# Two-layer hybrid diffusion step with grouped experts: destinations and order of the last row gathers, and an unrolled step loop on VectorE and ScalarE

**Trace summary.** How to read it: one execution, slowest core, us unless ns; L and a number is a source line. 1 busy time by engine, 2 the same in 40 slices (tenths; PEclk the granted TensorE clock), 3 DMA queues, 4 the chain that set the end, 5 groups by cost and what they waited for, 6 DMA issues and landing times.

```text
span 1070.0 us, 20675 instructions
## 1 busy us (share of the span) xinstructions
PE 1016.7 (95%) x7322; PEld 551.9 (52%) x7323; DVE 622.8 (58%) x1318; ACT 399.8 (37%) x810; POOL 205.9 (19%) x309
## 2 busy tenths in 40 slices
PE   3999999999999889999989999999999988999987
PEld 1566555555544454555456665555654435555442
DVE  0335455656535886666574545576734687776557
ACT  0332224444311126666433222444521114666550
POOL 0124358000000010010152435800000001000021
PEclk9999999999999999999999999999999999999998
DMA  9960005786800569999980000477250068999936
GB/s 349 373 181 1 1 0 205 276 310 248 332 21 38 197 270 408 419 419 417 374 297 6 1 0 1 185 290 284 86 212 20 40 221 357 420 418 417 411 136 252
DMA packets 71619, 237.90 MB, mean 222 GB/s; under 512 B 12192, under 2 KB 27568, under 8 KB 57216
## 3 DMA queue, kind: packets, MB, share of 16 engines
q1 hardware_dynamic: 59600, 195.36, 47.6%
q0 software_dynamic: 6480, 23.60, 6.0%
q10 hardware_dynamic: 5472, 18.12, 4.2%
HBM read 211.53 MB, written 25.53 MB: 222 GB/s over the span
## 4 chain that ended last, share of the span: by engine, by line
PE 81%; DVE 6%; DMA 5%; issue 3%; POOL 1%; SPq 1%; another core or an unknown queue 1%; ACT 1%; DVEq 0%; ACTq 0%; POOLq 0%
PE pair L1084 13%; PE bank L1166 13%; PE pair L801 8%; PE pair L1193 7%; PE pair L816 6%; PE pair L934 5%; PE bank L711 4%; PE pair L833 4%; PE bank L850 4%; PE bank L970 3%; PE bank L949 3%; DMA big<-ada_w 2%; PE pair L1132 2%; PE bank L785 2%; DMA y_rows<-big 1%
## 5 line engine op out<-in xcount | busy, mean ns | idle before, releaser
L1166 PE MATMUL bank<-big,actT 128*32 (+2 forms) x1168 | 178.6, 379 | 4.1 <-DVE big L2291 2.2
L1499 ACT ACTIVATE actT<-big 128x1024 f32 x138 | 144.3, 1055 | 71.7 <-PE bank L1166 27.0
L1166 PE MATMUL bank<-actT 128*32 128x256 f32 x1840 | 164.7, 379 | 0.0
L1084 PE MATMUL pair<-big,actT 128*128 128x512 f32 x320 | 142.7, 598 | 0.0
L1166 PEld LDWEIGHTS bank<-big,actT 128*32 128x32 f32 (+1 forms) x1168 | 98.9, 114 | 82.0 <-issue 23.7
L801 PE MATMUL pair<-big,actT 128*128 128x384 f32 (+1 forms) x320 | 95.1, 453 | 0.2 <-ACT actT L1256 0.2
L1084 PEld LDWEIGHTS pair<-big,actT 128*128 128x128 f32 x320 | 59.0, 190 | 67.8 <-issue 67.6
L1193 PE MATMUL pair<-big 128*32 (+2 forms) x384 | 92.9, 606 | 0.7 <-ACT big L1514 0.4
L2022 DVE TENSOR_REDUCE mx<-pair 128x1 f32<-128x640 f32 x64 | 52.7, 823 | 65.1 <-PE pair L935 65.0
L1166 PEld LDWEIGHTS bank<-actT 128*32 128x32 f32 x1840 | 86.3, 110 | 0.0
L1193 PE MATMUL pair<-actT,big 128*32 128x512 f32 x368 | 85.3, 607 | 0.0
(11 more groups left out here) (303 smaller groups left out, 1627.8 us busy)
## 6 DMA issues: line engine op xcount, KB each, us to landing
big<-ada_w SPq DMA_DIRECT2D x48, 1024.0 KB, 6.3
big<-w_gate SPq DMA_DIRECT2D x32, 1024.0 KB
big<-w_up SPq DMA_DIRECT2D x32, 1024.0 KB
big<-w_down SPq DMA_DIRECT2D x32, 1024.0 KB
y_rows<-big ACTq DMA_DIRECT2D x24, 512.0 KB, 7.5
big<-w_out SPq DMA_DIRECT2D x4, 2048.0 KB, 10.1
big<-mod_rows SPq DMA_DIRECT2D x16, 512.0 KB, 7.0
h_rows<-big ACTq DMA_DIRECT2D x10, 512.0 KB, 2.7
```

Source lines behind the costliest of these rows:

```text
L1084: m = mm(dst, actT[:, k, t * P:(t + 1) * P], vw.wo[n][:, k, :], start=(k == order[0]), stop=(k == order[-1]))
L1166: m = mm(dst[lo:lo + m_, 0:DE], xgT[:, k, lo:lo + m_], weights(c, k % 4 * DE, DE), start=(k == 0), stop=(k == DC - 1), tile_position=(0, l ...
L1499: f(parts[1][i % 3], slot[:, i * PIECE:(i + 1) * PIECE], ACT.Copy).then_inc(w_a, 1)
```

**Starting point.**

| what | before |
|---|---|
| device time, median of 3 (lowest to highest) | 1071.81 us (1069.85 to 1072.05) |
| profiled execution: own time / span of its trace | 1071.81 us / 1070.0 us |
| PE busy | 1016.7 us (95%) |
| DVE busy | 622.8 us (58%) |
| ACT busy | 399.8 us (37%) |
| POOL busy | 205.9 us (19%) |
| chain that ended last | PE 81%; DVE 6%; DMA 5%; issue 3%; another core or an unknown queue 1% |
| instruction queues q8 and q14 | 34 and 33 packets, 0.56 and 0.27 MB |

**Task.**

```
def moe(h, router_w, router_b, w_gate, w_up, w_down):
    ...
    wts = jnp.take_along_axis(scores, idx, axis=-1)
    wts = wts / jnp.sum(wts, axis=-1, keepdims=True)
    gates = jnp.sum(jax.nn.one_hot(idx, N_EXPERTS, dtype=jnp.float32) * wts[..., None], axis=1).astype(h.dtype)
    a = jnp.einsum('td,edf->tef', t, w_gate)
    b = jnp.einsum('td,edf->tef', t, w_up)
    act = jax.nn.silu(a) * b * gates[:, :, None]
    return jnp.einsum('tef,efd->td', act, w_down).reshape(B, L, D)

def trunk_layer(x, cond, p, router_w, router_b, latent_ctx):
    ...
    x = x + gate1 * (jnp.concatenate([pool_out, attn], axis=-1) @ p['w_out'])
    h2 = rms_norm(x, p['norm2_g']) * (1 + scale2) + shift2
    x = x + gate2 * moe(h2, router_w, router_b, p['w_gate'], p['w_up'], p['w_down'])
    return x, ckv, kr
```

**Modification.** The early gathers go to other buffers and wait for other things: the wait for the products of the last step but one before the first of them is gone, and waits for products of the last step (and, in layer 1, for the long finished output of `new_ckv`) stand before the second or third. In layer 0 `row_rs` of tile 0 is queued behind the first of the six late gathers, not ahead of all six. VectorE adds tile 0's one-hot rows before its gathered ones in layer 0; in layer 1 only one of tile 0's two gathered rows is added before the last `yb`. The step loops of VectorE and ScalarE, with run-time indices, become straight code for steps 1 to 8 and one `If` for each of the steps 9 to 17. TensorE keeps its loop.

```diff
@@ early_rows_of
             if l == 0:
-                return at(29696, D) if i == 1 else at(22528 + (i - 2) * D, D)
-            return at(12288 + (i - 1) * D, D)
+                return flat[:, 0:D] if i == 1 else lay[l].comb[i]
+            if i == 1:
+                return at(35840, D)
+            return at((i - 2) * D, D) if i < 6 else at(6144 + (i - 6) * D, D)
@@ ScalarE
-                    act.dma_start(y_rows[bass.ds(n * P, P), :], yb).then_inc(b_st, 16)
+                    act.dma_start(y_rows[n * P:(n + 1) * P, :], yb).then_inc(b_st, 16)
...
-                for n in range(1, NSTEP_MIN - 2):
+                for n in range(1, NSTEP_MIN - 1):
                     part = step(n, part, False)
-                with act.Fori(NSTEP_MIN - 2, n_more) as i:
-                    step(i, part_place(i), False)
+                for n in range(NSTEP_MIN - 1, NSTEP - 1):
+                    with act.If(n_more > n):
+                        step(n, part_place(n), False)
                 step(n_more, part_place(n_more), True)
@@ GpSimd
                 reached(b_t, n_steps)
                 reached(b_st, before * 16)
-                reached(used, used_in(before, 5))
                 pool.wait_ge(e_idx, l + 1)
                 for t in EARLY[l]:
                     for w in range(2):
+                        i = 2 * EARLY[l].index(t) + w
+                        if i == 1 and l + 1 == DEPTH:
+                            pool.wait_ge(keep_out, 16 * DEPTH)
+                        if i == (1 if l == 0 else 2):
+                            reached(used, used_in(n_steps, 3))
+                        if i == 2 and l == 0:
+                            reached(used, used_in(n_steps, 5))
                         rows(early_rows_of(l, t, w), slot_e, t, w)
                 if l + 1 < DEPTH:
-                    row_rs(0, l + 1)
                     reached(b_end, 16)
                     for t in range(len(EARLY[l]), NT):
                         for w in range(2):
                             rows(vw.comb[2 * t + w], slot_i, t, w)
+                            if t == len(EARLY[l]) and w == 0:
+                                row_rs(0, l + 1)
@@ VectorE, start of layer 1
                     evac_low(0)
+                    link(add_last(l - 1, 0))
                     link(add_early(l - 1, 0, 0))
-                    link(add_early(l - 1, 0, 1))
-                    add_last(l - 1, 0).then_inc(c_x, 1)
+                    add_early(l - 1, 0, 1).then_inc(c_x, 1)
                     norm(0)
@@ VectorE, last step of layer 1 and end
                     if last and l + 1 == DEPTH:
                         link(add_early(l, 0, 0))
-                        link(add_early(l, 0, 1))
...
-                for n in range(1, NSTEP_MIN - 2):
+                for n in range(1, NSTEP_MIN - 1):
                     part = step(n, part, False)
-                with ve.Fori(NSTEP_MIN - 2, n_more) as i:
-                    step(i, part_place(i), False)
+                for n in range(NSTEP_MIN - 1, NSTEP - 1):
+                    with ve.If(n_more > n):
+                        step(n, part_place(n), False)
                 step(n_more, part_place(n_more), True)
 
             l = DEPTH - 1
-            link(add_early(l, 1, 0))
             for t in range(NT):
-                if t > 1:
+                if t > 0:
                     link(add_early(l, t, 0))
-                if t > 0 and t not in DIAG[l]:
+                if t not in DIAG[l]:
                     link(add_early(l, t, 1))
                 add_last(l, t).then_inc(c_x, 1)
```

**Estimate beforehand.** TensorE was taken to bound the steps, VectorE and GpSimd to pace two hand-overs. Gains of 3.7 us in layer 1 and 1.5 us in layer 0, 5.2 us off 1071.8, gave 1066.6 us, range 1061 to 1078 us.

**Outcome.** The edit cost 0.69% of the run time.

| | before | after |
|---|---|---|
| device time, median of 4 runs each (lowest to highest) | 1070.83 us (1069.3 to 1072.05) | 1078.28 us (1076.81 to 1080.42) |
| ratio, 95% interval | | 1.0069 (1.0047 to 1.0092): slower |
| span of the profiled execution | 1070.0 us | 1079.4 us |
| instruction packets, q8 / q14 | 34 / 33 | 34 / 42 |

The account below looks back on a forecast made before the run.

Parts of the forecast that it names:

- if the unrolled code has its instructions at hand: Layer 1's last step: condition under which two VectorE waits shrink by about 4.0 plus 3.9, some 7.9 us.
- The sum of gains: 3.7 us in layer 1's last step and 1.5 us in layer 0: 5.2 us off 1071.8.
- the rival: Both layers: some six skipped Ifs on two engines refetch instructions, adding some 7 us per layer, near 1080 us; slower 0.26.
- 2 us of slack: Taken off the skipped Ifs' cost of 1.5 us each, per layer; the prediction doesn't say where it lies.
- The gain at the end of layer 1: Layer 1's last step: 7.9 us less of VectorE waiting, net 5.5 us, of which about 3.7 us was expected.
- the moved add and its wait: Layer 1: tile 0's second add moves behind the last result, about 1.3 us; its first may wait about 1 us.
- two thirds of that: Layer 1's last step: share of the net 5.5 us expected, as some fetching may remain: about 3.7 us.
- The wait that was feared for tile 0's first gathered row: End of layer 1: tile 0's first add may now wait for its gather, about 1 us.
- The stall before: Layer 1's last step, kernel before: VectorE idles 4.93 and 4.50 us, taken for its own instructions arriving late.
- The gain behind layer 0: Behind layer 0: late gathers start one place earlier, tile 1's norm factor comes 1 to 2 us sooner; counted 1.5 us.

Follow-up runs that it names:

- the change with the factor first: The change with tile 0's norm factor queued on GpSimd ahead of the wait for the last store and all six late gathers, still unrolled: 1078.66 us, ratio 1.0065.

**Why the prediction was wrong.**

The forecast was 1066.6 us, faster with a chance of 0.56; measured were 1078.28 us (1070.83 before), just outside the range of 1061 to 1078 us, and the other way. **The main cause is the chain of Ifs that VectorE and ScalarE skip between the last step but one and the last step of each layer.** The kernel before with nothing but this unrolling takes 1079.66 us against 1071.65 us; the change with the loops put back takes 1066.88 us; the change with the chain cut to the steps that these inputs need takes 1065.84 us. What the skipped Ifs wait for, instructions, is read from the traces and was not isolated by a run.

*The step that failed: "if the unrolled code has its instructions at hand".* The sum of gains was made on this condition and put the skipped Ifs at nothing; the case in which it fails was the rival, with about one chance in four (slower: 0.26). It failed in every kernel with the full chain. In layer 0 seven Ifs are skipped, and ScalarE stands for 4.50 us in the middle of them; in layer 1 six are skipped and it stands for 2.40 us behind them. ScalarE's and VectorE's weight copies come late, so TensorE starts the last quarter of layer 0's last gate and up products after 4.96 us of waiting, and then runs most of them at half clock (granted clock 0.50 from 531.2 to 534 us). Against the kernel with the loops put back, the stretch from layer 0's last step to layer 1's first is 9.3 us longer (371.9 and 362.6 us) and layer 1's last step to the end 3.2 us (37.6 and 34.4 us). That instruction loads are what is waited for is read from three things: nothing of another engine ends the hole, it lies between two instructions of the sequencer itself, neither of which waits for anything, and two 8 KB instruction packets fall into each of ScalarE's standstills, at 525.19 and 526.08 us in layer 0 and at 1045.73 and 1046.27 us in layer 1. The Trainium skill, Runtime: NRT & Kernel Launch, section Instruction fetch mechanics, says that a taken branch whose target lies outside the two loaded pages has to wait for a fetch by DMA; the trace agrees, with one standstill of 2.40 or 4.50 us in a chain of jumps most of which cost 0.15 us each. The same section gives this as a reason for unrolling; in this kernel the unrolled copies were what had to be jumped over.

*The rival's price.* The prediction's rival was that each skipped If refetches instructions. It was put as 1.5 us for each, less 2 us of slack, some 7 us a layer; no row of the kernel before shows either number. The outcome was near (1078.28 us against 1080), and that was luck, as the make-up was another: ScalarE has one standstill in the chain, not six short ones. In layer 0, with weights on 83.9% of the DMA engines' time around it, it took 4.50 us; in layer 1, with little but the store of `yb` on about a quarter of their time, 2.40 us. That the load makes the difference is likely, but no run separated it from the place in the chain. Layer 1's part doesn't show against the kernel before: from its last step to the end it takes 37.6 us, 37.8 before, as there the other edits win back what the chain costs. With the unrolling alone it is 37.9 us: TensorE's wait ahead of the turning of the activation, 4.28 us before, is then 1.74 us, but a wait of 2.68 us for ScalarE's weight copy has come ahead of it.

*The gain at the end of layer 1: the size near, the mechanism wrong.* Forecast were 7.9 us in the last step, from unrolled code that has its instructions at hand, less 2.3 us for the moved add and its wait, and two thirds of that, 3.7 us (the rest of 7.9 less 2.3 is 5.6 us, not the 5.5 us of the prediction, which changes nothing). With the loops put back the last step gives 7.0 us and the tail takes back 3.5 us: 1.3 us for the add, 1.06 us of VectorE waiting for gathered rows, 0.34 and 0.55 us for TensorE's products. The net of 3.5 us is near the forecast by luck: it comes without the unrolling, and with the unrolling alone the scaling stays at 20.2 us behind the step's first product, 20.1 us before. It comes from the other edits; in them only two of the ten gathers go out before the last step's products are waited for. The wait that was feared for tile 0's first gathered row is 0.34 us, ahead of a scaling that waits for TensorE anyway. The stall before was put down to VectorE's instructions. More likely they were TensorE's: in the kernel before the one instruction packet between 1038 and 1044 us is a 16 KB one of q8, at 1038.8 us, TensorE's weight loads have a gap from 1039.0 to 1043.7 us, and VectorE has nothing to compute until TensorE reports. With the loops put back such a packet comes at 1039.6 us, and the gap in the weight loads is 1.7 us. No run separated the two engines. About a quarter of the 7.0 us is a clock effect: before, the down products ran partly at 1.2 GHz after TensorE's 4.28 us of idleness (granted clock 0.50 from 1044 to 1048 us) and took 5.55 us, 3.64 us with the loops put back. Another 1.8 us lie between their end and the scaling (1.96 us before, 0.15 us with the loops put back), at full clock; what ended that wait the profile can't name.

*The gain behind layer 0: right, and larger.* Forecast were 1.5 us, for a norm factor of tile 1 that comes 1 to 2 us sooner. With the loops back, the first step of layer 1 follows layer 0's last scaling after 350.3 us, 353.4 us before, so 3.1 us. Tile 1's factor comes 1.3 us sooner behind that scaling (17.0 us, 18.3 before), and the rest is mostly the clock, which the forecast had not counted: TensorE waits 1.44 us ahead of tile 1 and not 2.36 us, and tile 1's products take 9.49 us and not 10.89. In the change as it is, 353.1 us, the gain is gone: the first late gather, which waits for the last store, follows the scaling by 10.4 us and not by 7.8, as the store takes 8.15 us to land and not 5.53. A weight load of 1,152 KB is issued 0.5 us ahead of this store, and 2.3 us behind it with the loops put back; weights take 45.6% and 7.4% of the DMA engines' time between store and gather. No run isolates this.

*The sum without the Ifs.* 5.2 us were forecast; the change less its unrolling brought 4.8 us (1066.88 against 1071.65 us), and with the short chain 5.8 us. One missing condition turned this into a loss of 7.5 us. The two parts don't simply add up: the unrolling costs 8.0 us on the kernel before (1079.66 against 1071.65 us) and 11.4 us on the other edits (1078.28 against 1066.88 us).

*What stays open.* The profiled execution after has 1.7 us more in the steps of layer 1 and 1.2 us more in those of layer 0 than before. In layer 0 the change with the loops put back takes as long as the change (136.3 us) and the change with the factor first does not (135.3 us), so this part follows none of the edits. In layer 1 it is an idle 2.24 us of TensorE at 914.7 us, 0.5 us after an instruction packet of q8. The change with the factor first has the same idle 2.24 us (149.6 us in these steps); the kernel with the unrolling alone (147.0 us) and the change with the loops put back (147.9 us) don't have it. No run isolates it.

**What to carry to other kernels.**

Before a loop with a run-time count is unrolled into a chain of Ifs, count what is skipped and see what waits behind it. Here most skipped Ifs cost 0.15 us, but each chain of six or seven had one standstill, 2.40 us in layer 1 and 4.50 us in layer 0, and it fell right in front of the work that every engine was waiting for. The loop that falls through into the last step had no such standstill; if it must be unrolled, keep the bodies that are seldom needed few: with one skipped If in layer 0 and none in layer 1 nothing was lost. When a change mixes edits, put each one back alone: here the other edits were worth 5 us together, and the unrolling cost 11 us on top of them. And when a gain comes, see which edit brings it: the shorter last step of layer 1, forecast for the unrolled code, came with the loops in place.

**What the runs showed of the hardware.**

- The standstill repeats: in the three kernels with the full chain (the change, the change with the factor first, the kernel before with the loops unrolled) ScalarE's sequencer stood 4.50, 4.56 and 4.58 us among the skipped Ifs of layer 0 and 2.40, 2.38 and 2.40 us behind those of layer 1, with two 8 KB instruction packets in each standstill. ScalarE's gap in layer 0's last step was 7.67, 7.71 and 7.72 us, 3.45 us with one If skipped, and 2.41 and 2.72 us with loops.
- Instruction packets come in two sizes, 16 KB on q8 (34 of them) and 8 KB on q14; the unrolled code for two engines raised only q14, from 33 to 42. The Trainium skill, Runtime: NRT & Kernel Launch, section Instruction fetch mechanics, says that the instruction memory is refilled in 16 KiB blocks; on q14 the trace shows 8 KB packets (5 packets, 0.04 MB), and whether two of them make up one such block no run shows.
- An earlier input can cost as much as it brings. With tile 0's norm factor 4 us earlier, TensorE waited 2.09 us in place of 1.44 us ahead of tile 1, its granted clock was then 0.52 for 3.5 us, and the 1.3 us gained were gone. The kernel before has the same dip at this place:

```profile
553.50:557.00 3.50, 3.50 (x10) 2.45 (x9) 3.02 (x7) 2.55 (x6) 2.32 (x4) 0.54 0.37 80
```
